# Gate and up products of a four-expert unit in one pass over four column tiles, and expert weights given back to the ring matrix by matrix

**Profile.** How to read it: one execution, slowest core, us unless ns; L and a number is a source line. 1 busy time by engine, 2 the same in 40 slices (tenths; PEclk the granted TensorE clock), 3 DMA queues, 4 the chain that set the end, 5 groups by cost and what they waited for, 6 DMA issues and landing times.

```text
span 1579.3 us, 26616 instructions
## 1 busy us (share of the span) xinstructions
PE 1437.8 (91%) x10869; PEld 916.1 (58%) x10870; DVE 495.7 (31%) x1299; ACT 254.1 (16%) x506; POOL 49.9 (3%) x70
## 2 busy tenths in 40 slices
PE   8997899998898898988999998999978989889797
PEld 6784665555455454554588766655544555545543
DVE  4225533122131231415123535331222312215142
ACT  2211211111011110111121632110111101101011
POOL 1000300000000000000100122000000000000000
PEclk9998899999999999989999998999999999999899
DMA  9740469898998989989762004598989889898860
GB/s 328 257 167 17 167 263 381 336 422 359 411 379 366 422 367 378 410 344 312 228 171 107 28 35 159 226 384 326 422 355 422 367 367 422 367 422 365 340 269 27
DMA packets 98483, 469.68 MB, mean 297 GB/s; under 512 B 24128, under 2 KB 42768, under 8 KB 45296
## 3 DMA queue, kind: packets, MB, share of 16 engines
q1 hardware_dynamic: 95696, 459.37, 72.9%
q0 software_dynamic: 2720, 9.37, 2.1%
HBM read 467.67 MB, written 1.05 MB: 297 GB/s over the span
## 4 chain that ended last, share of the span: by engine, by line
PE 79%; DMA 13%; DVE 4%; issue 1%; SPq 1%; ACT 1%; POOL 0%; DVEq 0%
PE work L1082 24%; DMA ring<-in_exp_w_up 12%; PE work L1115 11%; PE acc L1133 9%; PE work L777 7%; PE work L1068 7%; PE work L786 5%; PE acc L1333 4%; PE acc L812 3%; PE work L993 1%; SPq L631 1%; PE acc L795 1%; PE work L1022 1%; PE work L1088 1%; PE work L752 1%
## 5 line engine op out<-in xcount | busy, mean ns | idle before, releaser
L1082 PE MATMUL work<-ring,z 128*64 128x256 f32 (+1 forms) x4096 | 466.2, 395 | 91.3 <-DMA ring<-in_exp_w_up 91.3
L1082 PEld LDWEIGHTS work<-ring,z 128*64 128x64 f32 (+1 forms) x4096 | 280.5, 131 | 262.7 <-issue 115.2
L1997 DVE TENSOR_TENSOR silu<-silu,work 128x256 f32<-128x256 f32 (+1 forms) x64 | 26.9, 420 | 557.4 <-ACT silu L1490 557.4
L1115 PE MATMUL work<-ring,hid 128*64 128x512 f32 (+1 forms) x1024 | 181.6, 595 | 0.0
L1068 PE MATMUL work<-onehot,bufA 128*128 128x128 bf16 x1664 | 157.7, 226 | 0.0
L1068 PEld LDWEIGHTS work<-onehot,bufA 128*128 128x128 bf16 x1664 | 137.0, 146 | 19.1 <-issue 19.0
L1490 ACT ACTIVATE silu<-work 128x256 f32<-128x256 f32 (+1 forms) x64 | 24.5, 382 | 619.1 <-PE work L1082 619.1
L1068 PE MATMUL work<-onehot,bufC 128*128 128x128 bf16 x832 | 119.3, 225 | 0.0
L777 PE MATMUL work<-xT,ring 128*128 128x256 f32 x512 | 117.0, 393 | 0.0
L777 PEld LDWEIGHTS work<-xT,ring 128*128 128x128 f32 x512 | 101.7, 199 | 14.0
L1115 PEld LDWEIGHTS work<-ring,hid 128*64 128x64 f32 (+1 forms) x1024 | 52.9, 125 | 96.0 <-issue 92.2
(11 more groups left out here) (358 smaller groups left out, 1198.1 us busy)
## 6 DMA issues: line engine op xcount, KB each, us to landing
ring<-in_exp_w_gate SPq DMA_DIRECT2D x130, 1024.0 KB, 11.7
ring<-in_exp_w_up SPq DMA_DIRECT2D x130, 1024.0 KB, 13.8
ring<-in_exp_w_down SPq DMA_DIRECT2D x130, 1024.0 KB, 11.3
ring<-in_mlstm_w_in SPq DMA_DIRECT2D x12, 1024.0 KB, 12.2
ring<-in_ple_gate_w SPq DMA_DIRECT2D x8, 1024.0 KB, 15.9
ring<-in_nsa_w_in SPq DMA_DIRECT2D x6, 1024.0 KB, 8.5
ring<-in_mlstm_w_out SPq DMA_DIRECT2D x4, 1024.0 KB, 12.7
ring<-in_nsa_w_in SPq DMA_DIRECT2D x16, 256.0 KB, 5.0
```

The costliest lines, as they stand in the source:

```text
L1082: last = mm(ps[slots, i * FF:(i + 1) * FF], xg[:, k, slots], wk, start=(k == 0), stop=(k == KD - 1))
L1115: ins = mm(banks[half][b * size:(b + 1) * size, :], turned[:, c:c + size], wk, start=(k == 0), stop=(k == 1))
L1997: frees(tt(hid_e[rows], sil_e[rows], ps[rows, FF:2 * FF], ALU.mult), st, ("gu", u))
```

**Starting point.**

| what | before |
|---|---|
| time, median of 3 runs | 1587.45 us (1578.94 to 1587.49) |
| profiled execution: its time, its span | 1581.12 us, 1579.3 us |
| PE busy | 1437.8 us (91%) |
| DVE busy | 495.7 us (31%) |
| ACT busy | 254.1 us (16%) |
| DMA moved | 469.68 MB, mean 297 GB/s |
| chain that ended last | PE 79%, DMA 13%, DVE 4% |
| PE idle ahead of L1082, ended by a DMA of up weights | 91.3 us |

**Computes.**

```python
def expert_block(args):
    xb, e = args
    return swiglu(xb, w_gate[e], w_up[e], w_down[e])   # (silu(x Wg) * (x Wu)) Wd
...
routed = routed_experts(xf, eidx, gw, w_gate, w_up, w_down)
shared = swiglu(xf, ws_gate, ws_up, ws_down).astype(jnp.float32)
return (routed + shared).astype(x.dtype).reshape(B, S, D)
```

**Modification.** In a stage with a B unit, gate and up of B become two passes, each over four experts: first the four gate products, each in a column tile of 32, then the four up products. They have a bank each, ("g", "B") and ("u", "B"), in place of ("gu", "Ba") and ("gu", "Bb"). The pieces of body B are loaded in the order of four gates, four ups, four downs. In body A the order within two experts becomes gate, gate, up, up. TensorE waits for the two gates of an A unit before the gate products and for the ups only after them, and signals `gate_read` after the gate products, on which SyncE refills those two slots. Down of B is moved ahead of gate and up of A0. Silu and the product for B are done once on 128 partitions, where they were done twice on 64.

```diff
-BA_GROUPS = [("gu", "Ba"), ("gu", "Bb"), ("xgL", "A0"), ("xgH", "A0"), ("turn", "B"), ("hot", "B"), ("gu", "A0"), ("y", "B", 0), ("y", "B", 1),
+BA_GROUPS = [("g", "B"), ("u", "B"), ("xgL", "A0"), ("xgH", "A0"), ("turn", "B"), ("hot", "B"), ("y", "B", 0), ("y", "B", 1), ("gu", "A0"),
...
-PIECE_GROUP = {"A": [("gu", "A0")] * 4 + [("gu", "A1")] * 4 + [("y", "A0", 1)] * 2 + [("y", "A1", 1)] * 2,
-               "B": [("gu", "Ba")] * 4 + [("gu", "Bb")] * 4 + [("y", "B", 1)] * 4}
+PIECE_GROUP = {"A": [("gate", "A0")] * 2 + [("gu", "A0")] * 2 + [("gate", "A1")] * 2 + [("gu", "A1")] * 2 + [("y", "A0", 1)] * 2 + [("y", "A1", 1)] * 2,
+               "B": [("g", "B")] * 4 + [("u", "B")] * 4 + [("y", "B", 1)] * 4}
...
-BODY = [(k, e) for pair in range(2) for e in (2 * pair, 2 * pair + 1) for k in "gu"] + [("d", e) for e in range(EPB)]
+BODY = {"A": [(k, e) for pair in range(2) for k in "gu" for e in (2 * pair, 2 * pair + 1)] + [("d", e) for e in range(EPB)],
+        "B": [(k, e) for k in "gud" for e in range(EPB)]}
...
-                def gate_up(ps, w, lo=0, size=CAP, wait_high=None):
-
-                    for i in range(2):
-                        for k in range(KD):
-                            if wait_high and i == 0 and k == KD // 2:
-                                wait_high()
-                            for b in range(len(w)):
-                                wk = w[b][i].rearrange("p (k c) -> p k c", k=KD)[:, k, :]
-                                slots = slice(lo + b * size, lo + (b + 1) * size)
-                                last = mm(ps[slots, i * FF:(i + 1) * FF], xg[:, k, slots], wk, start=(k == 0), stop=(k == KD - 1))
+                def expert_product(ps, col, w, size, wait_high=None):
+
+                    for k in range(KD):
+                        if wait_high and k == KD // 2:
+                            wait_high()
+                        for b in range(len(w)):
+                            wk = w[b].rearrange("p (k c) -> p k c", k=KD)[:, k, :]
+                            slots = slice(b * size, (b + 1) * size)
+                            last = mm(ps[slots, col:col + FF], xg[:, k, slots], wk, start=(k == 0), stop=(k == KD - 1))
                     return last
...
+                    def gate_up_of(u):
+                        body, j = (1 if st.both else 0), (4 if u == "A1" else 0)
+                        w = weights(body, range(j, j + 2))
+                        ps = st_wait_free(pe, st, ("gu", u))
+                        low, upper = gathered(u)
                         low()
-                        fills(gate_up(ps, [w[0:2], w[2:4]], lo, size, upper), st, ("gu", u))
+                        expert_product(ps, 0, w, CAP, upper).then_inc(sem("gate_read"), 1)
+                        fills(expert_product(ps, FF, weights(body, range(j + 2, j + 4)), CAP), st, ("gu", u))
+
+                    def gate_up_of_four():
+                        w = weights(0, range(0, 4))
+                        ps = st_wait_free(pe, st, ("g", "B"))
+                        low, upper = gathered("B")
+                        low()
+                        fills(expert_product(ps, 0, w, CAP_B, upper), st, ("g", "B"))
+                        w = weights(0, range(4, 8))
+                        fills(expert_product(st_wait_free(pe, st, ("u", "B")), 0, w, CAP_B), st, ("u", "B"))
...
                     if st.both:
-                        gate_up_of("Ba", 0, CAP_B)
-                        gate_up_of("Bb", 2 * CAP_B, CAP_B)
+                        gate_up_of_four()
                         gather_of("A0", HOT["A0"])
                         turn_of("B")
+                        down_of("B")
                     gate_up_of("A0")
-                    if st.both:
-                        down_of("B")
```

More of the change, by code:

```diff
@@ L110 @@
 UNITS = 4 + 3 * N_BA + 1
-GATES = 4 + 4 * N_BA
+A_GATES = 4 + 2 * N_BA
 HALVES = 2 * (UNITS - 1)
@@ L122 @@
     unit0: int
-    gate0: int
+    a_gate0: int
     body0: int
@@ L138, in unit, with a_gate @@
         return self.unit0 + (["B", "A0", "A1", "next"] if self.both else ["A0", "A1", "next"]).index(u)
-    def gate(self, u):
-        return self.gate0 + (["Ba", "Bb", "A0", "A1"] if self.both else ["A0", "A1"]).index(u)
+    def a_gate(self, u):
+        return self.a_gate0 + ["A0", "A1"].index(u)
     def col(self, u):
@@ L159, in stage @@
     n = N_BA - 1
-    return Stage(BA_GROUPS, at + 2 * na + n * nb, None, 4 + 3 * n, 4 + 4 * n, 2 + 2 * n, 4 + 8 * n)
-PIECE_GROUP = {"A": [("gu", "A0")] * 4 + [("gu", "A1")] * 4 + [("y", "A0", 1)] * 2 + [("y", "A1", 1)] * 2,
-               "B": [("gu", "Ba")] * 4 + [("gu", "Bb")] * 4 + [("y", "B", 1)] * 4}
+    return Stage(BA_GROUPS, at + 2 * na + n * nb, None, 4 + 3 * n, 4 + 2 * n, 2 + 2 * n, 4 + 8 * n)
+PIECE_GROUP = {"A": [("gate", "A0")] * 2 + [("gu", "A0")] * 2 + [("gate", "A1")] * 2 + [("gu", "A1")] * 2 + [("y", "A0", 1)] * 2 + [("y", "A1", 1)] * 2,
+               "B": [("g", "B")] * 4 + [("u", "B")] * 4 + [("y", "B", 1)] * 4}
 AT, LOOP_AT = {}, []
@@ L230 @@
         for _j, _g in enumerate(PIECE_GROUP[_kind]):
-            USED[PIECE_LOOP[_layer] + _body * LOOP_PIECES + _j] = ("bank", stage(_layer, _name).at(_g))
+            _st = stage(_layer, _name)
+            USED[PIECE_LOOP[_layer] + _body * LOOP_PIECES + _j] = (("gate", _layer * A_GATES + _st.a_gate(_g[1]) + 1) if _g[0] == "gate"
+                                                                  else ("bank", _st.at(_g)))
     for _j in range(3):
@@ L581, in wait_slot @@
                         sp.wait_ge(rows_used, at)
+                    elif how == "gate":
+                        sp.wait_ge(sem("gate_read"), at)
                     elif how == "pg":
@@ L617, in _ @@
                 exp_w = {k: a[n][layer] for k, n in (("g", "exp_w_gate"), ("u", "exp_w_up"), ("d", "exp_w_down"))}
-                for j, (kind, e) in enumerate(BODY):
+                for j, (kind, e) in enumerate(BODY["A"]):
                     wait_slot(n0 + j)
@@ L623, in _, with load_body @@
                 sp.wait_ge(sem("ids_ready"), layer + 1)
-                def load_body(col, wait):
+                def load_body(body, col, wait):
                     ids = [sp.value_load(ids_i[0:1, bass.ds(col + e, 1)], min_val=0, max_val=NE - 1) for e in range(EPB)]
-                    for j, (kind, e) in enumerate(BODY):
+                    for j, (kind, e) in enumerate(BODY[body]):
                         wait(j)
@@ L631, in load_body, with wait_read_by @@
                         sp.dma_start(ring[:, (n0 + j) % RING, :], src).then_inc(landed[(n0 + j) % RING], 16)
-                load_body(0, lambda j: wait_slot(n0 + LOOP_PIECES + j))
-                load_body(4, lambda j: wait_slot(n0 + 2 * LOOP_PIECES + j))
+                def wait_read_by(st, group):
+                    if group[0] == "gate":
+                        sp.wait_ge(sem("gate_read"), st.count(layer * A_GATES + st.a_gate(group[1]) + 1, 2))
+                    else:
+                        st_full(sp, st, group)
+                load_body("A", 0, lambda j: wait_slot(n0 + LOOP_PIECES + j))
+                load_body("B", 4, lambda j: wait_slot(n0 + 2 * LOOP_PIECES + j))
                 with sp.Fori(0, N_BA - 1) as i:
                     st = stage(layer, "loop", i)
-                    load_body(i * 8 + 8, lambda j: st_full(sp, st, PIECE_GROUP["B"][j]))
-                    load_body(i * 8 + 12, lambda j: st_full(sp, st, PIECE_GROUP["A"][j]))
-                load_body(8 * N_BA, lambda j: wait_slot(n0 + (N_BODIES - 1) * LOOP_PIECES + j))
+                    load_body("A", i * 8 + 8, lambda j: wait_read_by(st, PIECE_GROUP["B"][j]))
+                    load_body("B", i * 8 + 12, lambda j: wait_read_by(st, PIECE_GROUP["A"][j]))
+                load_body("A", 8 * N_BA, lambda j: wait_slot(n0 + (N_BODIES - 1) * LOOP_PIECES + j))
                 for j in range(3):
@@ L1209, in weights, with gathered @@
                         return pieces
-                    def gate_up_of(u, lo=0, size=CAP):
-                        first_j = 4 if u in ("A1", "Bb") else 0
-                        w = weights(1 if st.both and u in ("A0", "A1") else 0, range(first_j, first_j + 4))
+                    def gathered(u):
+                        if u == "A1" or (u == "A0" and st.both):
+                            return [lambda g=g: st_read(pe, st, (g, u)) for g in ("xgL", "xgH")]
+                        return [lambda h=h: st_gathered(pe, st, h) for h in range(2)]
+                    def gate_up_of(u):
+                        body, j = (1 if st.both else 0), (4 if u == "A1" else 0)
+                        w = weights(body, range(j, j + 2))
                         ps = st_wait_free(pe, st, ("gu", u))
[L1215 to L1218, removed]
+                        low, upper = gathered(u)
                         low()
-                        fills(gate_up(ps, [w[0:2], w[2:4]], lo, size, upper), st, ("gu", u))
```

(32 more changed lines are left out.)

**Predicted.** The prediction took the weight stream to bound the expert loops. Closing its gap saves 70 us, and 3 us a layer at the ends may be taken back by a lower clock: 1515 us, range 1499 to 1547 us.

**Outcome.** New time over old: 0.940, so faster.

The kernel took 1488.89 us, the median of four runs (1486.28 to 1490.9), against 1583.85 us for the kernel before in the same comparison: a ratio of 0.940, with a 95% interval of 0.937 to 0.944. The profiled execution has a span of 1484.5 us, 94.8 us shorter than before, so its parts can be laid side by side.

A forecast was written before the change was run, and what follows sets the result against it.

The forecast's parts named there:

- The weight stream is the floor, 59.6 us a stage: Expert loops, stage with a B unit: loading 25.2 MB without a gap at 422 GB/s would take 59.6 us, not 64.6.
- The gap of about 4.6 us: Middle of a B stage: loads stall about 4.6 us because down B, behind A0's gate and up, still holds slots.
- Four tiles take B's 128 records from 13.2 to 7.3 us: B's gate and up products: four column tiles cut them to about 7.3 us, and TensorE's stage from 58.1 to about 52.
- TensorE's saved time itself is not added: Stages with a B unit: TensorE's shorter work brings no gain of its own, becoming waits for DMA.
- 5.0 us in each of 14 stages, 70 us: Both expert loops: loads without a gap save 5.0 us in each of 14 stages, 70 us.
- earlier refills and shorter tail: Each layer's expert loop: earlier first refills and less work behind the last piece may save 3 us a layer.
- A lower clock after the new waits: TensorE after the added waits: a lower clock may take back the 3 us a layer; no size of its own.
- The way to the other side: B stages: gap moves between gates and ups, turned-values copy exposed, 1.5 us a stage, near 1608 us; slower: 0.02.

**Why the prediction was wrong.**

The forecast was 1515 us with a range of 1499 to 1547; 1488.9 us were measured. The direction and the mechanism held, and the gain was under-sized: 72 us were forecast, and the two traces differ by 94.8.

**The main cause of the outcome.** The two expert loops are bound by the stream of expert weights, and it had stood still in the middle stages because the down product of the four-expert unit B came behind gate and up of A0 and held the slots that the next loads needed. The time in which it stood still fell from 55.9 to 13.6 us in the first layer's loop, which went from 524.5 to 479.5 us, and the second layer's went from 525.9 to 479.6 us: 91.3 us together, of the 94.8. Moving B's down product ahead, with nothing else changed, brought 78 us (1585.6 to 1507.5 us). That bytes are the limit now is shown with half the bytes of each load: the changed kernel took 1384.9 us, and a stage with a B unit 50.9 us instead of 59.6.

**The weight stream is the floor, 59.6 us a stage.** Right: the middle stages take 59.6 us at 422 GB/s.

**The gap of about 4.6 us comes from down B behind gate and up of A0.** Right: in the kernel before the engines moved 49 GB/s from 434.2 to 439.0 us, until down B's slots were refilled. With down B moved ahead alone the stream had no gap in the middle stages. But it isn't the only way to close most of it: with B's passes over four tiles and the finer releases, and down B left late, the kernel took 1510.4 us.

**Four tiles take B's 128 records from 13.2 to 7.3 us and TensorE to about 52 us a stage.** Right: two passes of 3.63 us, and TensorE was busy for 259.5/5 = 51.9 us of a middle stage.

**TensorE's saved time itself is not added, it turns into waits for DMA.** Right in the main. With B's four products made as two pairs, TensorE was busy for 59 us more and the kernel took 1495.4 us, 6.5 us more. Where TensorE hardly waits, in the first stage with a B unit, its saved time did count. Its busy time and the span fell by nearly the same amount, 97.8 and 94.8 us, by coincidence.

**5.0 us in each of 14 stages, 70 us, and 3 us a layer at the ends.** This is the step that failed, in size. It priced all stages like one in the middle, and took a middle stage as 64.6 us where their mean is 65.0. By the two traces, both layers together, in us less than before (72 is the median of 1587.45 us that was known then, less 1515):

| part | forecast | measured |
|---|---|---|
| ten stages in the middle | 50 | 54.5 |
| first stage with a B unit of each layer | 10 | 21.7 |
| last stage of each layer | 10 | 15.2 |
| earlier refills and shorter tail, 3 a layer | 6 | in the two rows above |
| taken back by a lower clock | -4, no size was given; it is what 72 leaves | not seen |
| outside the loops | 0 | 3.4 |
| sum | 72 | 94.8 |

The largest miss is at the ends, 36.9 us against 26. The first stage with a B unit went from 61.5 to 50.9 us in the first layer. Pieces lie ready in the ring there, so TensorE was busy for 50.5 of the 50.9 us: the stage runs at TensorE's own pace, and TensorE's saved time counts. A price per middle stage has no term for it. The last stage went from 70.9 to 63.4 us: it loses the gap of the middle stages and, besides, A0's gates are done when its last up lands. With down B moved ahead alone, 41.6 us of work stood behind that landing, in the changed kernel 36.6. The sum should have been made for the whole loop: the stream's bytes at 422 GB/s, plus its idle time ahead of the middle stages, plus the work behind the end. Between those two kernels the last two terms differ by 3.4 and 5.0 us, and the loops by 8.6.

**A lower clock after the new waits may take that back.** It went the other way. In the kernel before TensorE waited for DMA ahead of A0 for up to 7.9 us at a time, and the granted clock behind it was 0.84 from 424.6 to 434.2 us, where gate and up took 8.64 us and not 7.06. The new waits for DMA are split over several places (the longest in the first loop 3.4 us), and the clock over the first loop was 0.99 against 0.95.

**The way to the other side: the gap moves to the wait between B's gates and ups, and early down B exposes the copy of the turned values.** It did not come about. The wait is there, 19.9 us in seven stages of the first loop, but it is TensorE's, and the stream ran on at 422 GB/s. For the copy TensorE waited 0.4 us in the whole first loop.

**Outside the loops.** The first loop began 4.3 us earlier (202.5 against 206.8 us), at a clock of 0.95 against 0.84 between 170 and 202 us. That isn't the change's: in the three variants of the changed kernel, whose code up to there is the same (two pairs, down B late, half the bytes), the loop began at 207.1, 206.6 and 205.8 us.

**What to carry to other kernels.**

Where loads pass through a ring and both the stream and the engine are over 90% busy, find the few us in which the stream stands still, and ask which slot it lacked and which instruction holds it. Moving that instruction forward may be all that is needed, and a faster engine with earlier releases may close most of the same gap a second time, with little added. Sum a loop as the stream's bytes at its unbroken rate, plus the idle time at its head, plus the work behind the landing that TensorE waits for last; the price of a middle stage times the number of stages leaves out the ends.

**What the runs showed that was not expected.**

A busy engine with little left to wait for lost almost nothing: with B's products on two tiles at a time the middle stages had TensorE busy for 55.8 of 59.2 us, and the stream stayed at 422 GB/s. A longer DMA in the chain of waits (21.05 us for one piece, where it was 14.2) went with a faster kernel; it was time in a fuller queue. And idle time cost TensorE twice in the changed kernel with down B put back behind gate and up of A0: after a wait that took the granted clock to 0.50, 32 records took 4.97 us, 1.4 us over their time at full clock.
